# Expert rows u and v gathered together, with the halves of the v product on separate partitions

## The chip, the cores and the metric

The kernel runs on the 8 cores of one Trainium2 chip, the same program on each, with no exchange between cores during the run. The metric is the time on the device, in microseconds, of the slowest of the 8 cores.

## The reference

One layer of a decoder trunk in float32: 512 tokens of width 1024. First comes token mixing (two kinds of causal attention between an input and an output projection), then channel mixing by a PEER layer, which is where the change lies. For each token the PEER layer forms 8 queries (`PEER_HEADS`), scores them against two sets of 128 keys, picks the best 16 of the 16 x 16 sums of the two best lists, and so names 8 x 16 = 128 experts out of 16,384. Each expert is one row u and one row v of 1024 numbers:

```
u = peer_u[ids_c]
a = gelu(einsum('chkd,cd->chk', u, h_c))
w = g_c * a
out = einsum('chk,chkd->cd', w, peer_v[ids_c])
```

The result is normed over its 1024 elements, scaled by a gate and added to the residual: `x + gt2 * rmsnorm(y, g_post_ffn)`.

## The kernel before

Each core computes the output of its own 64 tokens (`OWN`). Keys and values of the attention are needed for all 512 tokens, so every core computes those in full; this, the modulation vectors and the output projection take the first half of the run.

The PEER stage works on 128 partitions: partition p below 64 holds token p with an even head, partition 64 + p the same token with an odd head. So 8 heads are 4 pairs (`PAIRS`), and 4 x 16 = 64 picks (`PICKS`) remain, each a column of 128 expert numbers in `ids`, one per partition. For pick n:

- GpSimd issues an indirect DMA that brings the 128 u rows (4 KB each, 512 KB) into slot n mod 8 of `u_rows` (L444), and one that brings the 128 v rows into slot n mod 10 of `v_rows` (L450). The loop at L453 issues u of pick n and then v of pick n - 2. The u gather first waits until the dot of pick n - 8 has been taken, the v gather until the matmuls of pick n - 10 are done.
- VectorE takes the dot of the u row with the token's h (L989), which leaves one number per partition.
- For a group of picks (`GROUPS`: fourteen groups of 4, then 2, 2, 2, 1, 1) ScalarE applies gelu (L631), and VectorE multiplies with the gate (L997) and spreads each weight on a 128 x 64 matrix `diag` with two diagonals (L1001), which also adds the two heads of a token.
- TensorE multiplies `diag` with the v rows in two matmuls of 512 columns (L1263), into partitions 0 to 63 of PSUM banks 0 and 1, accumulating over all 64 picks.

Each engine runs its own instruction stream in the written order, and semaphores join them. Between groups VectorE also chooses the experts of the later pairs (`choose`, after groups 1, 4 and 8): the gathers of picks 16, 32 and 48 wait for those. TensorE forms the queries of pair 2 ahead of group 0, and those of pair 3 ahead of group 2 (L1219). ScalarE copies them out behind the gelu of groups 0 and 5.

After the last matmul ScalarE squares and sums one bank at a time (L643), VectorE multiplies each bank with the gate row (L1019, L1022), adds the two sums (L1024), takes mean and inverse (L657, L658), ScalarE the root (L647), and VectorE scales and adds the residual, one half at a time (L1030). The two halves leave on the queues of ScalarE (L649) and SyncE (L353). The gate row and the residual row come from TensorE (L1242, L1247) and are copied out of PSUM by ScalarE (L622, L626), each as 64 partitions x 1024.

## Time and profile before

| what | value |
|---|---|
| median of 3 runs | 450.68 us (450.26 to 459.77) |
| profiled execution: its own time by the profile, the span of its slowest core | 446.1 us |
| spans of its 8 cores | 428.5 to 446.1 us |
| TensorE busy | 336.1 us (75%) |
| VectorE busy | 261.7 us (59%) |
| GpSimd busy | 156.9 us (35%) |
| ScalarE busy | 98.7 us (22%) |
| moved by DMA | 123.39 MB, mean 277 GB/s |

Shares are shares of the span of the slowest core. PE is TensorE's matmuls, PEld its weight loads, DVE VectorE, ACT ScalarE, POOL GpSimd, SP SyncE. Float32 matmuls are recorded twice per call of the program, so the 128 calls at L1263 stand as 256. The stage of the gathers covers the second half of the span: the first gather is issued between 206 and 214 us, depending on the core. What lies around the span in a timed run is the difference between the two times at the head of the table, 4.6 us.

### The profile page before, as it was taken

Reading aid. Unit: us, or ns where it says so; the run is one execution under the profiler, and the core shown is the slowest. Engines: PE = TensorE matmul, PEld = TensorE weight load, DVE = VectorE, ACT = ScalarE, POOL = GpSimd, SP = SyncE. Lnnn points to the kernel's source line nnn. Section 1 sums busy time; section 2 is a strip of 40 time slices with the busy share of each in tenths; the row PEclk is TensorE's granted clock in tenths of the full one; section 3 lists DMA queues with packets and bytes.
Section 4 is the critical chain, followed back from the end, with each engine's and each line's share of the span. In section 5 each row is a group of like instructions: output and inputs, shape, how many; then the busy total and the mean of one; then the engine's idle time right before and its main releaser. Section 6 shows DMA issues by size and latency. Waiting matters only on the chain.

```text
span 446.1 us, 3955 instructions; the slowest of 8 cores (428.5 to 446.1 us)
## 1 busy us (share of the span) xinstructions
PE 336.1 (75%) x1372; PEld 202.8 (45%) x1372; DVE 261.7 (59%) x591; ACT 98.7 (22%) x193; POOL 156.9 (35%) x186
## 2 busy tenths in 40 slices
PE   3437996999999999998700996899575719845874
PEld 1215884878888888836600735432121203211211
DVE  2599675358767897164620599853343497334462
ACT  4334452443233353021200310200000110000012
POOL 2076011001032000000674067177477337477400
PEclk9998999999999999998955999599789869969998
DMA  7995999988889748950599779399999989999951
GB/s 177 319 309 172 284 338 323 318 317 289 294 281 328 249 167 286 338 222 0 165 317 324 278 221 386 149 284 336 331 338 324 388 284 317 308 327 350 361 235 26
DMA packets 27364, 123.39 MB, mean 277 GB/s; under 512 B 3566, under 2 KB 3822, under 8 KB 21840
## 3 DMA queue, kind: packets, MB, share of 16 engines
q0 software_dynamic: 22288, 90.55, 60.6%
q1 hardware_dynamic: 4400, 31.90, 21.6%
q10 hardware_dynamic: 656, 0.69, 0.7%
q8 instruction: 11, 0.18, 0.2%
q14 instruction: 9, 0.07, 0.1%
HBM read 122.84 MB, written 0.29 MB: 276 GB/s over the span
## 4 chain that ended last, share of the span: by engine, by line
PE 43%; DMA 20%; issue 13%; DVE 11%; POOL 10%; another core or an unknown queue 1%; ACT 1%; SPq 0%; DVEq 0%; POOLq 0%
DMA u_rows<-in_peer_u,ids 8%; PE ps L1219 5%; POOL v_rows L450 5%; PE ps L1263 5%; POOL u_rows L444 5%; DMA a_raw<-in_w_ada 5%; PE ps L1039 4%; DMA v_rows<-in_peer_v,ids 4%; PE ps L1040 4%; PE ps L1041 4%; DVE a_raw L694 3%; PE ps L1137 3%; PE ps L1085 3%; DMA xt<-in_xt_in 3%; PE ps L1105 2%
## 5 line engine op out<-in xcount | busy, mean ns | idle before, releaser
L1263 PE MATMUL ps<-v_rows,diag 128*64 128x512 f32 x256 | 126.5, 651 | 42.4 <-DVE diag L1001 23.2
L989 DVE CUSTOM_DVE_ANT_0 u_rows<-u_rows,ps 128x1024 f32<-128x1024 f32 x64 | 76.7, 1219 | 70.9 <-DMA u_rows<-in_peer_u,ids 37.3
L1263 PEld LDWEIGHTS ps<-v_rows,diag 128*64 128x64 f32 x256 | 36.7, 150 | 130.0 <-issue 99.7
L444 POOL DMA_INDIRECT u_rows<-in_peer_u,ids x64 | 60.6, 947 | 84.3 <-DVE ids L971 49.2
L450 POOL DMA_INDIRECT v_rows<-in_peer_v,ids x64 | 60.8, 951 | 52.6 <-PE ps L1263 26.5
L694 DVE CUSTOM_DVE_ANT_0 a_raw<-a_raw,silu_row 128x1024 f32<-128x1024 f32 x48 | 60.2, 1285 | 10.4 <-DMA a_raw<-in_w_ada 10.4
L400 POOL DMA_DIRECT2D a_raw<-in_w_ada x16 | 8.8, 549 | 101.7 <-DVE mod_sum L694 101.7
L1039 PE MATMUL ps<-w_hi,ht_hi 128*128 128x512 f32 x64 | 27.5, 429 | 15.1 <-DVE ht_lo L723 7.6
L631 ACT ACTIVATE act_sb<-dots 128x4 f32<-128x4 f32 (+2 forms) x19 | 3.9, 205 | 146.1 <-issue 81.8
L718 DVE TENSOR_TENSOR w_lo<-w_raw,w_hi 128x1024 fp32r<-128x1024 f32 x16 | 20.7, 1296 | 18.3 <-ACT w_hi L496 18.3
L1219 PE MATMUL ps<-h,w_pq 128*128 128x64 f32 x192 | 24.2, 285 | 5.2 <-issue 5.2
L1040 PE MATMUL ps<-w_lo,ht_hi 128*128 128x512 f32 x64 | 26.8, 419 | 0.0
L1219 PEld LDWEIGHTS ps<-h,w_pq 128*128 128x128 f32 x192 | 23.8, 204 | 6.6 <-issue 6.6
L1041 PE MATMUL ps<-w_hi,ht_lo 128*128 128x512 f32 x64 | 26.5, 415 | 0.0
L1039 PE MATMUL ps<-ht_hi,w_hi 128*128 128x512 f32 x64 | 26.0, 406 | 0.0
L1041 PE MATMUL ps<-ht_hi,w_lo 128*128 128x512 f32 x64 | 25.0, 391 | 0.0
L1040 PE MATMUL ps<-ht_lo,w_hi 128*128 128x512 f32 x64 | 25.0, 390 | 0.0
L1039 PEld LDWEIGHTS ps<-w_hi,ht_hi 128*128 128x128 f32 x64 | 13.2, 206 | 19.3 <-DVE w_lo L718 8.7
L1247 PE MATMUL ps<-product,ones 128*64 128x512 f32 x4 | 3.3, 986 | 23.7 <-issue 23.7
L496 ACT ACTIVATE w_hi<-w_raw 128x1024 fp32r<-128x1024 f32 x16 | 16.8, 1053 | 13.1 <-PE ps L1041 13.0
L997 DVE TENSOR_TENSOR weight<-gate,act_sb 128x4 f32<-128x4 f32 (+2 forms) x19 | 3.1, 164 | 25.5 <-ACT act_sb L631 23.0
L1085 PE MATMUL ps<-h_own,w_raw 128*128 128x64 f32 x128 | 15.4, 273 | 0.0
(230 smaller groups left out, 447.5 us busy)
## 6 DMA issues: line engine op xcount, KB each, us to landing
a_raw<-in_w_ada POOLq DMA_DIRECT2D x16, 1024.0 KB, 7.3
a_raw<-in_w_ada SPq DMA_DIRECT2D x8, 1024.0 KB, 15.6
w_raw<-in_w_kq SPq DMA_DIRECT2D x8, 1024.0 KB, 10.6
w_pq<-in_w_pq SPq DMA_DIRECT2D x4, 2048.0 KB, 13.4
wo_sb<-in_w_o POOLq DMA_DIRECT2D x4, 1024.0 KB, 16.0
w_raw<-in_w_v SPq DMA_DIRECT2D x3, 1024.0 KB, 20.7
xt<-in_xt_in SPq DMA_DIRECT2D x4, 576.0 KB, 9.0
w_raw<-in_w_v SPq DMA_DIRECT2D x2, 512.0 KB, 15.4
```

What stands on the lines that cost most here:

```text
L444: pool.indirect_dma_start(u_rows[:, n % U_SLOTS, :], None, peer_u, bass.IndirectOffsetOnAxis(ap=ids[:, n:n + 1], axis=0)).then_inc(u_loade ...
L450: pool.indirect_dma_start(v_rows[:, n % V_SLOTS, :], None, peer_v, bass.IndirectOffsetOnAxis(ap=ids[:, n:n + 1], axis=0)).then_inc(v_loade ...
L496: act.activation(w_hi[:, s % SPLIT_SLOTS, :], w_raw[:, w % W_SLOTS, half * D:(half + 1) * D], ACT.Copy).then_inc(hi_done, 1)
L694: V.tensor_tensor_reduce(tile, tile, silu_row[:, :], 1.0, 0.0, ALU.mult, ALU.add, mod_sum[:, at // KD, at % KD:at % KD + 1]).then_inc(ada_ ...
L718: V.tensor_tensor(w_lo[:, s % SPLIT_SLOTS, :], w_raw[:, w % W_SLOTS, half * D:(half + 1) * D], w_hi[:, s % SPLIT_SLOTS, :].bitcast(F32), A ...
L989: V.tensor_tensor_reduce(u_rows[:, slot, :], u_rows[:, slot, :], ps[:, 5:7, :].rearrange("p a n -> p (a n)"), 1.0, 0.0, ALU.mult, ALU.add, ...
L1039: mm(dst, l_hi, r_hi, start=start, stop=False)
L1040: mm(dst, l_hi, r_lo, start=False, stop=False)
L1041: return mm(dst, l_lo, r_hi, start=False, stop=stop)
L1085: done = mm(ps[:, 2, 0:OWN], w_raw[:, w % W_SLOTS, D + k * P:D + (k + 1) * P], h_own[:, k, :], start=(k == 0), stop=(k == KD - 1))
L1219: done = mm(ps[:, 2, c * OWN:(c + 1) * OWN], w_pq_sb[j][:, k, c, :], h2[:, k, 0, :], start=(k == 0), stop=(k == KD - 1))
L1263: done = mm(ps[0:OWN, half, :], diag[:, g % DIAGS, e, :], v_rows[:, slot, half * HALF:(half + 1) * HALF], start=(n == 0), stop=(n == PICKS ...
```

## The change

The host puts each expert's u and v rows side by side in one table with rows of 8 KB. One indirect DMA per pick brings both into one of 11 joint slots, and a slot is refilled when the matmuls of its pick are done. The two v matmuls of a pick now write partitions 0 to 63 and 64 to 127 of one PSUM bank, so the final norm works on 128 x 512: one square, one product, one scaling, and a small matmul that adds the two halves' sums and hands them to all 128 partitions. Gate row and residual row are laid out alike. The joint slots take the place in SBUF of the second half of `held_ht`, of the raw and split weights, and of `xt` and `wo_sb`.

```diff
-A_SLOTS, W_SLOTS, SPLIT_SLOTS, U_SLOTS, V_SLOTS, SQ_SLOTS = 3, 3, 2, 8, 10, 4
+A_SLOTS, W_SLOTS, SPLIT_SLOTS, UV_SLOTS, SQ_SLOTS = 3, 3, 2, 11, 4
...
-        stacked = sb("stacked", [P, OWN])
+        halves = sb("halves", [P, 2, OWN])
+        stacked = halves[:, 0, :]
...
-        u_rows = sb("u_rows", [P, U_SLOTS, D])
+        w_pq1 = sb("w_pq1", [P, KD, 4, P])
+        with ExitStack() as s:
+            w_pq0 = sb("w_pq0", [P, KD, 4, P], F32, s)
+        uv_rows = sb("uv_rows", [P, UV_SLOTS, 2 * D])
...
-            sp.wait_ge(out_ready, 2)
-            sp.dma_start(out[:, HALF:], product[0:OWN, HALF:]).then_inc(out_stored, 16)
+            sp.wait_ge(out_ready, 1)
+            sp.dma_start(out[:, HALF:], product[OWN:, 0:HALF]).then_inc(out_stored, 16)
...
-            def gather_u(n):
+            def gather(n):
                 if n < TOPK and n % EARLY == 0:
                     pool.wait_ge(ids_ready, n // EARLY + 1)
                 elif n % TOPK == 0:
                     pool.wait_ge(ids_ready, n // TOPK + TOPK // EARLY)
-                if n >= U_SLOTS:
-                    pool.wait_ge(u_used, n - U_SLOTS + 1)
-                pool.indirect_dma_start(u_rows[:, n % U_SLOTS, :], None, peer_u,
-                                        bass.IndirectOffsetOnAxis(ap=ids[:, n:n + 1], axis=0)).then_inc(u_loaded[n % U_SLOTS], 16)
-
-            def gather_v(n):
-                if n >= V_SLOTS:
-                    pool.wait_ge(v_used, n - V_SLOTS + 1)
-                pool.indirect_dma_start(v_rows[:, n % V_SLOTS, :], None, peer_v,
-                                        bass.IndirectOffsetOnAxis(ap=ids[:, n:n + 1], axis=0)).then_inc(v_loaded[n % V_SLOTS], 16)
+                if n >= UV_SLOTS:
+                    pool.wait_ge(v_used, n - UV_SLOTS + 1)
+                pool.indirect_dma_start(uv_rows[:, n % UV_SLOTS, :], None, peer_uv,
+                                        bass.IndirectOffsetOnAxis(ap=ids[:, n:n + 1], axis=0)).then_inc(uv_loaded[n % UV_SLOTS], 16)
             for n in range(PICKS):
-                gather_u(n)
-                if n >= V_LAG:
-                    gather_v(n - V_LAG)
-            for n in range(PICKS - V_LAG, PICKS):
-                gather_v(n)
+                gather(n)
...
-            for half, bank in enumerate((3, 7)):
-                done = act.activation(gate2[:, half * HALF:(half + 1) * HALF], ps[0:OWN, bank, :], ACT.Copy)
-            done.then_inc(gate2_ready, 1)
+            act.activation(gate2[:, :], ps[:, 3, :], ACT.Copy).then_inc(gate2_ready, 1)
...
+            act.wait_ge(v_used, PICKS)
+            act.activation(y_sq[:, :, :].rearrange("p k t -> p (k t)"), ps[:, 0, :], ACT.Square, accum_out=last[:, 0:1]).then_inc(out_sq, 1)
             act.wait_ge(out_inv, 1)
-            act.activation(last[:, 3:4], last[:, 2:3], ACT.Sqrt).then_inc(out_rstd, 1)
+            act.activation(last[:, 2:3], last[:, 1:2], ACT.Sqrt).then_inc(out_rstd, 1)
...
-                    slot = n % U_SLOTS
-                    dve.wait_ge(u_loaded[slot], 16 * (n // U_SLOTS + 1))
-                    V.tensor_tensor_reduce(u_rows[:, slot, :], u_rows[:, slot, :], ps[:, 5:7, :].rearrange("p a n -> p (a n)"),
+                    slot = n % UV_SLOTS
+                    dve.wait_ge(uv_loaded[slot], 16 * (n // UV_SLOTS + 1))
+                    V.tensor_tensor_reduce(uv_rows[:, slot, 0:D], uv_rows[:, slot, 0:D], ps[:, 5:7, :].rearrange("p a n -> p (a n)"),
                                            1.0, 0.0, ALU.mult, ALU.add, dots[:, n:n + 1]).then_inc(u_used, 1)
...
+            dve.wait_ge(out_sq, 1)
+            steps.count(V.tensor_tensor(product[:, 0:HALF], ps[:, 0, :], gate2[:, :], ALU.mult))
+            dve.wait_ge(out_sum_mm, 1)
+            mean_and_inverse(last[:, 1:2], ps[:, 1, 0:1], D).then_inc(out_inv, 1)
             dve.wait_ge(x1_rows_out, 1)
             dve.wait_ge(out_rstd, 1)
+            V.scalar_tensor_tensor(product[:, 0:HALF], product[:, 0:HALF], last[:, 2:3], x1_rows[:, :], ALU.mult, ALU.add).then_inc(out_ready, 1)
...
-                        done = mm(ps[0:OWN, half, :], diag[:, g % DIAGS, e, :], v_rows[:, slot, half * HALF:(half + 1) * HALF],
-                                  start=(n == 0), stop=(n == PICKS - 1))
+                        done = mm(ps[half * OWN:(half + 1) * OWN, 0, :], diag[:, g % DIAGS, e, :],
+                                  uv_rows[:, slot, D + half * HALF:D + (half + 1) * HALF],
+                                  start=(n == 0), stop=(n == PICKS - 1), skip_group_check=True)
                     done.then_inc(v_used, 1)
+
+            pe.wait_ge(out_sq, 1)
+            mm(ps[:, 1, 0:1], halves[:, :, :].rearrange("p h t -> p (h t)"), last[:, 0:1], start=True, stop=True).then_inc(out_sum_mm, 1)
...
-        "peer_u": a["peer_u"][0],
-        "peer_v": a["peer_v"][0],
+        "peer_uv": np.concatenate([a["peer_u"][0], a["peer_v"][0]], axis=1),
```

## Rows read from the trace of the kernel before

**Rows 1.** Cores view: span and mean granted TensorE clock of two cores.
```profile
core 2: 438.0 us, clock 0.922
...
core 7: 446.1 us, clock 0.866
```

**Rows 2.** Page, chain that ended last: share of the span by engine.
```profile
PE 43%; DMA 20%; issue 13%; DVE 11%; POOL 10%; another core or an unknown queue 1%; ACT 1%; SPq 0%; DVEq 0%; POOLq 0%
```

**Rows 3.** Stages, core 1: us, busy by engine (count), granted clock, DMA share, GB/s.
```profile
290.00:320.00 30.00, 19.28 (x40) 5.55 (x38) 16.32 (x31) 0.78 (x4) 19.83 (x21) 0.89 1.00 329
```

**Rows 4.** DMA view, core 7, 300 to 340 us: packets moved, by size.
```profile
DMA packets 3609, 13.17 MB, mean 329 GB/s; under 512 B 398, under 2 KB 398, under 8 KB 3608
```

**Rows 5.** Stages, core 7, columns as in rows 3.
```profile
245.00:256.00 11.00, 8.68 (x32) 6.70 (x32) 2.13 (x13) 1.76 (x3) 0.00 (x0) 0.53 0.73 278
256.00:267.00 11.00, 11.00 (x27) 3.52 (x26) 10.46 (x37) 1.68 (x3) 7.91 (x9) 1.00 0.73 215
278.00:290.00 12.00, 10.51 (x39) 8.22 (x39) 7.40 (x31) 1.49 (x2) 0.00 (x0) 0.53 0.54 218
```

**Rows 6.** Timeline of TensorE, core 5: start, us, instructions, idle before them.
```profile
244.26 3.32 PE L1247 MATMUL ps<-product,ones 128*64 128x512 f32 x4 [23.73 <-issue]
```

**Rows 7.** Timeline, core 7: the first v matmuls, and one choice on VectorE.
```profile
253.18 14.96 PE L1263 MATMUL ps<-v_rows,diag 128*64 128x512 f32 x32
...
254.33 0.49 DVE L919 MAX8 top_v<-ps 128x8 f32<-128x128 f32 x2
...
263.19 0.26 DVE L978 TENSOR_SCALAR gate<-gate_exp,gate_sum 128x16 f32<-128x16 f32 x1
```

**Rows 8.** Tile views, core 7: durations ns (min/median/max), first and last start.
```profile
L444 POOL DMA_INDIRECT u_rows<-in_peer_u,ids x64: 941/945/1170, 214.2 to 415.4; - x64
L989 DVE CUSTOM_DVE_ANT_0 u_rows<-u_rows,ps x64: 1207/1221/1223, 220.5 to 433.0; 128x1024 f32<-128x1024 f32 x64
...
L450 POOL DMA_INDIRECT v_rows<-in_peer_v,ids x64: 939/945/1117, 218.0 to 422.6; - x64
```

**Rows 9.** DMA views, core 7, 60 to 70, 70 to 80, 80 to 90 us.
```profile
DMA packets 500, 3.66 MB, mean 366 GB/s; under 512 B 52, under 2 KB 52, under 8 KB 54
...
DMA packets 442, 3.13 MB, mean 313 GB/s; under 512 B 60, under 2 KB 60, under 8 KB 60
...
DMA packets 432, 3.17 MB, mean 317 GB/s; under 512 B 46, under 2 KB 46, under 8 KB 46
```

**Rows 10.** DMA view, core 7, 100 to 120 us: GB/s in 40 slices.
```profile
GB/s 0 0 0 0 66 197 131 344 410 442 426 361 442 459 393 360 377 377 311 295 279 246 344 344 426 410 426 442 410 410 410 410 426 66 33 33 33 229 16 115
```

**Rows 11.** DMA view, core 7, 430 to 440 us: GB/s in 40 slices.
```profile
GB/s 344 360 344 246 262 262 262 295 246 229 229 197 197 180 180 148 147 115 98 115 82 115 115 49 66 0 0 0 0 0 0 0 0 0 0 0 0 0 0 0
```

**Rows 12.** Timeline, core 7, the end.
```profile
425.50 1.22 DVE L989 CUSTOM_DVE_ANT_0 u_rows<-u_rows,ps 128x1024 f32<-128x1024 f32 x1 [0.97 <-DMA u_rows<-in_peer_u,ids]
...
432.96 1.22 DVE L989 CUSTOM_DVE_ANT_0 u_rows<-u_rows,ps 128x1024 f32<-128x1024 f32 x1 [0.56 <-DMA u_rows<-in_peer_u,ids]
434.22 5.36 PE L1263 MATMUL ps<-v_rows,diag 128*64 128x512 f32 x12 [0.47 <-DMA v_rows<-in_peer_v,ids]
434.65 0.22 DVE L1001 TENSOR_TENSOR diag<-stacked,weight 128x64 f32<-128x64 f32 x1
439.62 0.59 ACT L643 ACTIVATE y_sq<-ps 64x512 f32<-64x512 f32 x1 [3.68 <-PE ps L1263]
440.41 0.68 DVE L1022 TENSOR_TENSOR product<-ps,gate 64x512 f32<-64x512 f32 x1
441.31 0.15 DVE L657 TENSOR_SCALAR last<-last 64x1 f32<-64x1 f32 x1
442.00 1.41 DVE L1030 SCALAR_TENSOR_TENSOR product<-product,last,x_rows 64x512 f32<-64x512 f32 x2 [0.35 <-ACT last L647]
443.43 0.53 SPq L353 DMA_DIRECT2D out<-product  x1
```

**Rows 13.** Timeline, core 7, near the start: small matmuls, and PE's wait before them.
```profile
16.78 2.29 PE L1051 MATMUL ps<-ones,sq_sum 128*128 128x1 f32 x10 [7.54 <-DVE sq_sum L680]
```

More of the change, by code:

```diff
@@ L46 @@
 GROUPS = [4] * 14 + [2, 2, 2, 1, 1]
-V_LAG = 2
 DIAGS = 4
@@ L161, in build_layer @@
             ht_lo = sb("ht_lo", [P, KD, T], F32R, s)
-        with ExitStack() as s:
-            w_pq01 = [sb(f"w_pq{j}", [P, KD, 4, P], F32, s) for j in range(2)]
-        ctx.enter_context(nc.sbuf_tensor("held_ht", [P, 2 * KD * T], F32))
-        with ExitStack() as s:
             w_raw = sb("w_raw", [P, W_SLOTS, 2 * D], F32, s)
@@ L275, in build_layer @@
         pq_loaded = [sem(f"pq_loaded{j}") for j in range(PAIRS)]
-        u_loaded = [sem(f"u_loaded{i}") for i in range(U_SLOTS)]
-        v_loaded = [sem(f"v_loaded{i}") for i in range(V_SLOTS)]
+        uv_loaded = [sem(f"uv_loaded{i}") for i in range(UV_SLOTS)]
         pool_steps, act_steps, dve_steps = sem("pool_steps"), sem("act_steps"), sem("dve_steps")
@@ L620, in _ @@
             act.wait_ge(x1_rows_mm, 1)
[L621 to L623 removed]
+            act.activation(x1_rows[:, :], ps[:, 3, :], ACT.Copy).then_inc(x1_rows_out, 1)
             act.wait_ge(gate2_mm, 1)
[L625 to L627 removed]
+            act.activation(gate2[:, :], ps[:, 3, :], ACT.Copy).then_inc(gate2_ready, 1)
             for g, size in enumerate(GROUPS):
@@ L636, in _ @@
             act.activation(spare[:, 1:2], ones[:, 0:1], ACT.Sqrt)
-            for half in range(2):
-                if half == 0:
-                    act.wait_ge(v_used, PICKS)
-                else:
-                    act.wait_ge(out_sq, 2)
-                done = act.activation(y_sq[0:OWN, :, :].rearrange("p k t -> p (k t)"), ps[0:OWN, half, :], ACT.Square,
-                                      accum_out=last[:, half:half + 1])
-                done.then_inc(out_sq, 1)
+            act.wait_ge(v_used, PICKS)
+            act.activation(y_sq[:, :, :].rearrange("p k t -> p (k t)"), ps[:, 0, :], ACT.Square, accum_out=last[:, 0:1]).then_inc(out_sq, 1)
             act.wait_ge(out_inv, 1)
-            act.activation(last[:, 3:4], last[:, 2:3], ACT.Sqrt).then_inc(out_rstd, 1)
+            act.activation(last[:, 2:3], last[:, 1:2], ACT.Sqrt).then_inc(out_rstd, 1)
             act.wait_ge(out_ready, 1)
@@ L1241, in _ @@
             for k in range(KD):
-                done = mm(ps[0:OWN, 3 if k < 4 else 7, (k % 4) * P:(k % 4 + 1) * P], x1[:, k, :], ident[:, :], start=True, stop=True)
+                done = mm(ps[k // 4 * OWN:(k // 4 + 1) * OWN, 3, (k % 4) * P:(k % 4 + 1) * P], x1[:, k, :], ident[:, :], start=True, stop=True)
             done.then_inc(x1_rows_mm, 1)
@@ L1245, in _ @@
             pe.wait_ge(gate2_spread_ready, 1)
-            for half, bank in enumerate((3, 7)):
-                done = mm(ps[0:OWN, bank, :], ones[:, 0:OWN], gate2_spread[:, 4 * half:4 * half + 4, :].rearrange("p k j -> p (k j)"), start=True, stop=True)
+            for half in range(2):
+                done = mm(ps[half * OWN:(half + 1) * OWN, 3, :], ones[:, 0:OWN], gate2_spread[:, 4 * half:4 * half + 4, :].rearrange("p k j -> p (k j)"), start=True, stop=True)
             done.then_inc(gate2_mm, 1)
```

52 lines of the change are left out of this document (17 added, 35 removed).

## The prediction

> **What bounds the kernel now.** I read the cores view first: the slowest cores end at 446.1 us, others at 438.0 [rows 1]. The chain that ended last names TensorE with 43% and DMA with 20% [rows 2], but it is a mean over two halves of the run that have different limits. The change lies in the second half, so I read that half by stages. There core 1 keeps its DMA engines busy with a share of 1.00 at 329 GB/s, while TensorE works 19.28 us of 30, VectorE 16.32 and GpSimd 19.83 [rows 3]. The DMA view of the same time on core 7 gives 329 GB/s too, nearly all of it in packets of 4 KB [rows 4]. So the gathers bound this half: 64 picks x 2 x 512 KB are 67.1 MB, which at 329 GB/s take 204.0 us, or 3.19 us for a pick. On core 7 the first gather is issued at 214.2 us [rows 8] and the last bytes come at 436.25 us (25 slices of 0.25 us with traffic from 430 on) [rows 11]. That is 222 us, 18 more than the bytes need. In three stages the DMA share is 0.73, 0.73 and 0.54 [rows 5], and (0.27 + 0.27) x 11 + 0.46 x 12 = 11.5 us are lost there. The cause is on TensorE: on core 5 it stands 23.73 us with no releaser that the profile shows [rows 6], and on core 7 the first v matmuls come only at 253.18 us [rows 7], so all slots fill and GpSimd stands. Core 1 has nothing of this in its stage.
>
> **The change part by part.**
>
> *Bytes and rate.* The bytes stay the same, so only the rate can move this term. No row shows 8 KB rows gathered by index. The nearest are loads of weights, in rows of 8 KB, in stretches in which the engines are busy throughout: 366, 313 and 317 GB/s [rows 9]. The ends are 67.1 / 0.366 = 183.3 us (20.7 less than now) and 67.1 / 0.313 = 214.4 us (10.4 more). What a row costs apart from its bytes bounds it a second way. In the closing drain the dots of the last four picks come 2.49 us apart ((432.96 - 425.50) / 3) [rows 12]; an engine moves 16 rows of 4 KB in that time, 155 ns each. The 8 KB loads reach 410 GB/s for long and 442 at times [rows 10], which is 320 to 297 ns a row of 8 KB against 311 ns for two of 4 KB. Over 512 joint rows per engine that is between 4.6 us lost and 7.2 us gained, if the engine alone set the pace. It doesn't: at 329 GB/s an engine takes 199 ns for 4 KB, so what lies between 155 and 199 ns is a wait that row length need not touch. I take the mean of rows 9, (3.66 + 3.13 + 3.17) MB in 30 us = 332 GB/s: 202.1 us, **1.9 us less**.
>
> *Issue.* 64 gathers of 0.95 us [rows 8] go from GpSimd. They were hidden: it issued 1 MB in 2 x 0.95 us and some gaps, where the engines need 3.19 us. If that cover were gone, GpSimd would be the bound at 61 us in all, so it can't.
>
> *The ring of 11 slots.* The new wait is GpSimd's, before gather n + 11, for the matmuls of pick n; behind it stand all later gathers. Gather n + 11 comes in time if it is issued before gather n + 10 has landed, 10 x 3.19 = 31.9 us after pick n landed, less the run-up of 4.7 us (first gather 214.2, first dot 220.5, less 1.6 us for the 512 KB itself) [rows 8]: 27 us. The first pick of a group of four waits for three more landings (9.6 us), then from the start of a dot to the end of `diag` 1.9 us (432.96 to 434.87) and its two matmuls 1.8 us (5.36 / 3) [rows 12]: 13.3 us. Behind a choice, 254.33 to 263.45 [rows 7], it is at most 9.1 us more: 22.4 us. Both are under 27, so I cost the wait at nothing; the cover is 4.8 us at the tightest. The dot of pick 7, which the choice for pair 1 follows, now needs 8 joint gathers (8.4 MB) landed and not 14 half ones (7.3 MB), so that choice moves back by 3.2 us; gathers 0 to 15 last 51 us and hide it. On a core whose TensorE stalls, 11 MiB are in flight when GpSimd stops, where it was 13 u and 10 v gathers: 0.5 MB less, 1.6 us a stall, 0 to 3.2 us for two. I take 0, the value of a core like core 1, and keep 3.2 for the range.
>
> *The end of the gathers.* Before, the last u landed ahead of the last v, and TensorE worked off three picks from 434.22 to 439.58 [rows 12]. Now the last pick lands whole, at 436.25 if the rate stays; dot to `diag` 1.91 us and one pick's matmuls 1.79 us follow: 439.95. **0.4 us more.**
>
> *The final norm.* From the first square (439.62) to the second output's issue (443.43) it took 3.81 us [rows 12]. Now it is one square, 0.79 us; the product, 0.68 us on VectorE, beside which the summing matmul (two records of 0.23 us) [rows 13] is hidden; mean, inverse and root 0.69 us (441.31 to 442.00); one scaling, 0.71 us; then both outputs are issued together. With 0.04 us of handover 2.9 us: **0.9 us less**. If the matmul and its two semaphores took 1.2 us they would outlast the product, and 0.4 us would be left. The new waits hold nothing else: TensorE and SyncE have nothing queued behind theirs.
>
> *Edits at nothing.* GpSimd fills and masks 128 columns where it did 64, under 0.3 us near the start: TensorE's small matmuls at 16.78 us wait 7.54 us for VectorE's sums, and what the masks feed is done before [rows 13]. The gate and residual rows are copied by ScalarE in one piece, ahead of the first group; the stretch is DMA bound, and if it weren't, it would gain.
>
> *Sum.* -1.9 + 0.4 - 0.9 = -2.4 us: 446.1 us of span become 443.7. The median of the runs shown lies 4.6 us above that span; what is around the span I leave as it is, so 450.68 - 2.4 = **448.3 us**.
>
> The two halves' matmuls are recorded one after the other now, 5.36 us for three picks [rows 12]. The Trainium skill says, in "TensorEngine Tiling (Array Packing)", Tiling Modes, that tiles of the array on other columns work independently and at the same time, which would halve a pick's 1.79 us; no run here shows it yet. On rows this is a rival: with 0.9 us in place of 1.79 at the end, everything else being bound by DMA, 447.4 us.
>
> **The rivals.** *Long rows run faster.* All of rows 9 are 8 KB rows and one of them runs at 366 GB/s; drain and peak rate allow 7.2 us by engine cost alone. At 366 GB/s the sum is -20.7 - 0.5: 429.5 us; half way, 439. For it: engines wait 44 ns on every 4 KB row, and if that wait belongs to the row and not to the bytes, half of it goes. Against it: 313 and 317 stand beside the 366, below today's 329, and both cores 1 and 7 show the same 329, as a limit behind the engines would. The Trainium skill, in "DMA: Bandwidth & Descriptors", Bandwidth, advises transfers of 1 MiB and more and gives 341 GB/s for 1 MB; worked out from that, an estimate, the gathers would take 196.8 us and the kernel 443.0. The trace differs in that transfers of 512 KB, queued behind each other, already keep the engines at a share of 1.00 [rows 3].
>
> *The slot comes back late.* Place: GpSimd's wait for pick n's matmuls. A joint slot is held until TensorE is done with it, its u half included, so a stall of TensorE stops the u rows as well. It decides from 27 us between landing and release on. A stall as on core 5 (23.73 us) in the full ring makes 13.3 + 23.7 = 37 us, so 10 us of idle DMA more than the forecast counts, with 3.2 us from the smaller ring: 461.5 us, slower. For it: rows 5 and 6. Against it: the slots of v made the same stop before.
>
> *8 KB rows gather worse.* At 313 GB/s the term is +10.4: 460.6 us.
>
> *The change doesn't do what it says*: if each 8 KB row went as two packets of 4 KB, only the tail would be left, -0.5: 450.2 us, within the forecast.
>
> **How the numbers follow.** Forecast 0.60 (of it 0.25 with overlapping halves), long rows faster 0.26, slot late 0.09, 8 KB rows worse 0.05. About 2% (9 us) is what a measurement of this kernel can tell from no change. The forecast's own range is 445 us (7.2 us on the rate would be the edge, half of it is taken) to 453 (+3.2 and no gain in rate). The first rival is spread from 429.5 to 442, and about three quarters of it lie above 433; the two that lose time lie above 460. Between 433 and 455 stand 0.60 + 0.20; 0.06 below and 0.14 above are left out. Below 441.7 lies most of the first rival, 0.24; above 459.7 most of those two, 0.13; 0.63 remain within 2%.
>
> **What would show it.** Right: 64 gathers of 1 MB, packets of 8 KB, a DMA share of 1.00 at 325 to 340 GB/s in the stages of rows 3; no wait of GpSimd for TensorE on a core that doesn't stall; the tail from the last square to the last issue near 2.9 us. Wrong: a rate above 345 or below 318 GB/s at a share of 1.00; or a share well under 1 between 290 and 400 us, with GpSimd waiting for the v matmuls. Whether the two halves overlap shows in the time of one pick's matmuls, 1.8 or 0.9 us.

## The result, and the profile after

The changed kernel takes 428.72 us (median of 4 runs, 428.26 to 429.24), the kernel before 450.47 in the same comparison; the ratio is 0.950 with a 95% interval of 0.943 to 0.957. That is 21.8 us faster, where 2.4 us were forecast, and below the range. Its profiled execution took 429.24 us with a span of 427.4 us, so 1.84 us lie around a span.

The comparison behind the ratio leaves out executions in which one die trails the other; in the kernels below that issue more than 64 gathers one die trails in most executions, so their medians are over all of them and the cores are told by die.

Cores view, after, the slowest core and the medians of the two dies (span, granted clock):

```profile
core 5: 427.4 us, clock 0.860
...
die 0 (median of its cores): 423.1 us, clock 0.836
die 1 (median of its cores): 424.2 us, clock 0.847
```

The page of after: packets, the queue of the gathers, the chain that ended last, and two of the costliest groups (busy us, mean ns, idle before and what ended most of it).

```profile
DMA packets 18147, 123.38 MB, mean 289 GB/s; under 512 B 2542, under 2 KB 2798, under 8 KB 4432
...
q0 software_dynamic: 13072, 90.55, 63.5%
...
DMA 42%; PE 35%; DVE 15%; issue 4%; POOL 2%; ACT 1%; SPq 0%; POOLq 0%; DVEq 0%
...
L1228 PE MATMUL ps<-uv_rows,diag 128*64 128x512 f32 x256 | 89.5, 861 | 97.7 <-DVE diag L976 97.7
...
L439 POOL DMA_INDIRECT uv_rows<-in_peer_uv,ids x64 | 60.6, 947 | 174.1 <-PE ps L1228 111.9
```

In the chain DMA and TensorE have changed places: 42% and 35%, against 20% and 43% [rows 2]. Stages of after, core 5 (us, busy by engine with count, granted clock, DMA share, GB/s), and its DMA view from 300 to 340 us:

```profile
245.00:256.00 11.00, 10.54 (x55) 6.04 (x56) 10.41 (x44) 2.73 (x4) 2.34 (x3) 0.74 0.98 331
256.00:267.00 11.00, 7.08 (x47) 4.35 (x46) 7.28 (x14) 0.21 (x1) 5.21 (x6) 1.00 1.00 337
...
278.00:290.00 12.00, 6.12 (x16) 1.60 (x16) 9.45 (x41) 2.88 (x5) 2.95 (x5) 0.72 0.98 337
290.00:320.00 30.00, 11.65 (x36) 3.48 (x36) 17.58 (x34) 0.97 (x4) 8.54 (x9) 0.76 1.00 336
...
DMA packets 1847, 13.44 MB, mean 336 GB/s; under 512 B 208, under 2 KB 208, under 8 KB 208
```

Two things are to be seen. The bytes now run at 336 GB/s in packets of 8 KB, half as many as before, where they ran at 329 [rows 4]. And the DMA share is 0.98 to 1.00 in the three stages in which the slowest core had 0.73, 0.73 and 0.54 [rows 5]. The tile view of core 5 gives the length of the stage (durations in ns, first and last start):

```profile
L439 POOL DMA_INDIRECT uv_rows<-in_peer_uv,ids x64: 939/945/1033, 212.5 to 397.5; - x64
L964 DVE CUSTOM_DVE_ANT_0 uv_rows<-uv_rows,ps x64: 1211/1220/1222, 220.0 to 418.3; 128x1024 f32<-128x1024 f32 x64
```

From the first gather to the start of the last dot it is 205.8 us; before it was 218.8 [rows 8], -13.0. The first gather comes 1.7 us earlier (212.5 for 214.2). From the last dot to the end it is 9.1 us for 13.1 (446.1 - 433.0), of which most was the last v rows' landing. Together -18.7 us, the difference of the spans. The other 3 us of the 21.8 lie between executions: the profiled one of before was a quick one of its kind (446.1 + 1.84 = 447.9, the median is 450.5).

The end of after, timeline of core 5:

```profile
418.30 1.22 DVE L964 CUSTOM_DVE_ANT_0 uv_rows<-uv_rows,ps 128x1024 f32<-128x1024 f32 x1 [0.36 <-DMA uv_rows<-in_peer_uv,ids]
...
420.27 1.08 PE L1228 MATMUL ps<-uv_rows,diag 128*64 128x512 f32 x4 [1.19 <-DVE diag L976]
...
421.40 0.60 ACT L620 ACTIVATE y_sq<-ps 128x512 f32<-128x512 f32 x1
...
422.14 0.38 PE L1234 MATMUL ps<-last,halves 128*128 128x1 f32 x2 [0.79 <-ACT y_sq L620]
422.19 0.69 DVE L991 TENSOR_TENSOR product<-ps,gate 128x512 f32<-128x512 f32 x1 [1.97 <-ACT y_sq L620]
...
423.49 0.75 DVE L996 SCALAR_TENSOR_TENSOR product<-product,last,x_rows 128x512 f32<-128x512 f32 x1 [0.35 <-ACT last L622]
424.27 0.53 SPq L348 DMA_DIRECT2D out<-product  x1
```

One pick's matmuls take 1.08 us where three took 5.36 [rows 12], and from the square to the issue of the outputs it is 2.87 us for 3.81.

### The profile page after: what moved, and what is told of

It reads as the page before. It is cut to its first block, busy times and chain, and to the rows that moved or that the text cites. A ratio compares the mean times of both kernels' runs of the same rounds, so it can differ in the third digit from the quotient of the medians.

```text
span 427.4 us, 3887 instructions; the slowest of 8 cores (418.8 to 427.4 us)
## 1 busy us (share of the span) xinstructions
PE 295.5 (69%) x1374; PEld 188.0 (44%) x1374; DVE 261.0 (61%) x588; ACT 96.9 (23%) x189; POOL 96.2 (23%) x122
## 4 chain that ended last, share of the span: by engine, by line
DMA 42%; PE 35%; DVE 15%; issue 4%; POOL 2%; ACT 1%; SPq 0%; POOLq 0%; DVEq 0%
DMA uv_rows<-in_peer_uv,ids 34%; DMA a_raw<-in_w_ada 5%; PE ps L1004 4%; PE ps L1006 4%; PE ps L1005 4%; PE ps L1228 3%; DVE a_raw L669 3%; PE ps L1050 3%; PE ps L1102 3%; DVE uv_rows L964 3%; DMA xt<-in_xt_in 3%; POOL uv_rows L439 2%; PE ps L1070 2%; PE ps L1090 2%; PE ps L1080 2%
## 5 line engine op out<-in xcount | busy, mean ns | idle before, releaser
L1228 PE MATMUL ps<-uv_rows,diag 128*64 128x512 f32 x256 | 89.5, 861 | 97.7 <-DVE diag L976 97.7
L964 DVE CUSTOM_DVE_ANT_0 uv_rows<-uv_rows,ps 128x1024 f32<-128x1024 f32 x64 | 77.4, 1220 | 83.8 <-DMA uv_rows<-in_peer_uv,ids 83.7
L439 POOL DMA_INDIRECT uv_rows<-in_peer_uv,ids x64 | 60.6, 947 | 174.1 <-PE ps L1228 111.9
L1228 PEld LDWEIGHTS ps<-uv_rows,diag 128*64 128x64 f32 x256 | 23.8, 196 | 161.2 <-DVE diag L976 113.2
L693 DVE TENSOR_TENSOR w_lo<-w_raw,w_hi 128x1024 fp32r<-128x1024 f32 x16 | 20.7, 1296 | 14.9 <-ACT w_hi L481 14.9
L1005 PE MATMUL ps<-w_lo,ht_hi 128*128 128x512 f32 x64 | 27.9, 436 | 0.0
L1184 PEld LDWEIGHTS ps<-h,w_pq 128*128 128x128 f32 x192 | 21.7, 192 | 0.8 <-issue 0.8
L1184 PE MATMUL ps<-h,w_pq 128*128 128x64 f32 x192 | 21.9, 275 | 0.0
L1050 PEld LDWEIGHTS ps<-h_own,w_raw 128*128 128x128 f32 x128 | 15.4, 195 | 0.2
L1006 PEld LDWEIGHTS ps<-w_hi,ht_lo 128*128 128x128 f32 x64 | 14.0, 218 | 3.1
L1005 PEld LDWEIGHTS ps<-w_lo,ht_hi 128*128 128x128 f32 x64 | 13.9, 217 | 2.8
```

What stands on the lines that cost most here:

```text
L439: pool.indirect_dma_start(uv_rows[:, n % UV_SLOTS, :], None, peer_uv, bass.IndirectOffsetOnAxis(ap=ids[:, n:n + 1], axis=0)).then_inc(uv_l ...
L693: V.tensor_tensor(w_lo[:, s % SPLIT_SLOTS, :], w_raw[:, w % W_SLOTS, half * D:(half + 1) * D], w_hi[:, s % SPLIT_SLOTS, :].bitcast(F32), A ...
L964: V.tensor_tensor_reduce(uv_rows[:, slot, 0:D], uv_rows[:, slot, 0:D], ps[:, 5:7, :].rearrange("p a n -> p (a n)"), 1.0, 0.0, ALU.mult, AL ...
L1005: mm(dst, l_hi, r_lo, start=False, stop=False)
L1006: return mm(dst, l_lo, r_hi, start=False, stop=stop)
L1050: done = mm(ps[:, 2, 0:OWN], w_raw[:, w % W_SLOTS, D + k * P:D + (k + 1) * P], h_own[:, k, :], start=(k == 0), stop=(k == KD - 1))
```

## The experiments

Where an engine is idle and the profile names nothing that released it, it writes "issue". On TensorE after 205 us the two dies of the kernel before differ in just that. TensorE's waits, before, core 7 and then core 1 (waiting line, what ended it, us in total, times, longest):

```profile
PE ps L1263 <- issue: 29.7, 9, 10.4
PE ps L1219 <- issue: 21.9, 13, 2.7
PE ps L1247 <- issue: 4.7, 1, 4.7
PE ps L1263 <- DVE diag L1001: 4.0, 1, 4.0
```
```profile
PE ps L1263 <- DVE diag L1001: 50.7, 12, 6.1
PE ps L1263 <- DMA v_rows<-in_peer_v,ids: 5.4, 7, 1.5
```

56 us on core 7, none on core 1; all four cores of die 1 have such time, none of die 0. But not all of it is lost. On the cores that have it, records of releases are missing too: the trace of core 7 holds 1961 records of DMA landings, that of core 1 has 3233 for the same program. So an ordinary wait can lose its name. Core 7, the longest of those waits:

```profile
366.32 0.48 DVE L1001 TENSOR_TENSOR diag<-stacked,weight 128x256 f32<-128x256 f32 x1
...
366.86 1.12 PE L1263 MATMUL ps<-v_rows,diag 128*64 128x512 f32 x1 [10.35 <-issue]
```

The 10.35 us end 0.06 us behind the `diag` that the matmuls need: it is the wait that core 1 shows by its name. The wait at L1247 is an ordinary one too: its matmuls need ScalarE's copy of the residual row (L622) and start 0.05 us behind it. That holds for the 23.73 us of rows 6 as well. What is late there is the copy. Core 5, TensorE and ScalarE:

```profile
218.57 1.96 PE L1242 MATMUL ps<-ident,x 128*64 128x128 f32 x16
...
243.14 1.07 ACT L622 ACTIVATE x_rows<-ps 64x512 f32<-64x512 f32 x2 [22.94 <-issue]
```

ScalarE starts it 22.94 us after its last work and 22.6 us after the end of the matmuls that it copies. It doesn't wait for instructions to be loaded: from 220 to 245 us only the gathers' queue moves anything (2183 packets), and no instruction queue.

So I call stands only the time by which work starts later than everything that it needs: TensorE's waits at the queries (L1219), where single matmuls come up to 2.7 us apart, and the delay of ScalarE's two copies, of the residual row and the gate row. Together that is 17 to 28 us on the cores of die 1 (27 on core 7) and nothing on die 0. After, it is 2.5 to 9.5 us, on die 0, most on core 3. What the stands cost is read best from the stage itself, from the first gather to the last dot: before, it takes 217.0 us on die 1 and 210.3 on die 0 (medians of the cores). So the question was which part of the change takes the stands away, and what the length of rows is worth beside that.

**1. Two gathers into the joint slots.** The kernel after, with u and v in two tables again.

```diff
-                pool.indirect_dma_start(uv_rows[:, n % UV_SLOTS, :], None, peer_uv,
-                                        bass.IndirectOffsetOnAxis(ap=ids[:, n:n + 1], axis=0)).then_inc(uv_loaded[n % UV_SLOTS], 16)
+                for half, rows in enumerate((peer_u, peer_v)):
+                    pool.indirect_dma_start(uv_rows[:, n % UV_SLOTS, half * D:(half + 1) * D], None, rows,
+                                            bass.IndirectOffsetOnAxis(ap=ids[:, n:n + 1], axis=0)).then_inc(uv_loaded[n % UV_SLOTS], 16)
```

> The changed kernel, but with two gathers of 4 KB rows per pick, from the two separate tables, into the same 11 joint slots; v halves, norm and slot waits stay as changed. Theory of the rows (8 KB rows carry the gain: the rate rises from 329 to 338 GB/s and TensorE's stalls go): rate 329 and stalls on some cores are back, 445 to 450 us. Theory of the ring (11 joint slots keep the engines fed): it stays at 428 to 432 us, DMA share near 1.00. Theory of TensorE (halves that overlap give the slots back sooner): 430 to 436 us, rate 329, no stalls.

455.32 us (6 runs, 450.60 to 462.54; before in the same call 450.95). The whole gain is gone. It is die 0 that stands here; core 3, TensorE's waits, then core 7 of the other die in the stage of rows 3:

```profile
PE ps L1229 <- issue: 51.4, 8, 11.5
PE ps L1229 <- DVE diag L977: 28.6, 3, 24.0
PE ps L1213 <- issue: 14.9, 1, 14.9
PE ps L1185 <- issue: 14.5, 10, 2.6
```
```profile
290.00:320.00 30.00, 14.46 (x44) 4.48 (x46) 21.48 (x66) 3.85 (x8) 16.48 (x17) 0.73 1.01 332
```

The 14.9 us at L1213 end at 234.06 us, behind ScalarE's copy, which comes at 233.41 us, 14.18 us after its last work, though the matmuls that it copies ended at 219.2. GpSimd meanwhile issues an unbroken run of 22 gathers, 1.21 us apart, from 213.66 to 240.2. With the queries (L1185) and a copy of the gate row that is 7.6 us late, core 3 stands for 36 us in all, the other cores of die 0 for 23 to 30. The line of the v matmuls (51.4 us) is again waits for `diag`. The slowest core of die 1, without stands, ends at 435.9, that of die 0 at 448.8.

**2. The gather alone.** The kernel before, with the joint table, one gather per pick and 11 slots; the v matmuls and the final norm as before.

```diff
-                        done = mm(ps[0:OWN, half, :], diag[:, g % DIAGS, e, :], v_rows[:, slot, half * HALF:(half + 1) * HALF],
+                        done = mm(ps[0:OWN, half, :], diag[:, g % DIAGS, e, :], uv_rows[:, slot, D + half * HALF:D + (half + 1) * HALF],
```

> The kernel before with the joint table, one gather of 8 KB rows per pick and the 11 joint slots alone; the v matmuls write two banks on partitions 0 to 63 and the final norm is the old one. Rows: all but the tail's gain, 430 to 432 us, rate 338. Ring: the same 430 to 432. TensorE: 444 to 450, as its matmuls take 1.8 us a pick again.

432.29 us (4 runs, 430.50 to 433.08), 18.7 less than before. Core 1 keeps TensorE busy 19.39 us of 30 and still has

```profile
290.00:320.00 30.00, 19.39 (x42) 5.75 (x40) 18.36 (x40) 2.37 (x6) 9.92 (x11) 0.89 0.99 344
```

Stands are 1.6 to 9.2 us, on die 0, as few as in the kernel after. So the joint gather with its ring of slots brings nearly all; 3.6 us are left for the halves and the norm (432.29 - 428.72, from two comparisons).

**3. The halves and the norm alone.** The kernel before, with 8 + 10 slots of 4 KB rows and the new matmuls and norm.

```diff
-                        done = mm(ps[0:OWN, half, :], diag[:, g % DIAGS, e, :], v_rows[:, slot, half * HALF:(half + 1) * HALF],
-                                  start=(n == 0), stop=(n == PICKS - 1))
+                        done = mm(ps[half * OWN:(half + 1) * OWN, 0, :], diag[:, g % DIAGS, e, :], v_rows[:, slot, half * HALF:(half + 1) * HALF],
+                                  start=(n == 0), stop=(n == PICKS - 1), skip_group_check=True)
```

> The kernel before with the v halves on separate partitions and the new final norm alone; 4 KB rows in 8 + 10 slots. Rows and ring: 447 to 449 us, only the norm's 0.9 us and about 0.9 us of the last picks' matmuls gained, stalls as before. TensorE: 430 to 436 us, the slots come back in time.

449.43 us (6 runs, 445.00 to 469.27; before 450.95): 1.5 us, less than the runs tell apart. Faster matmuls don't take the stands away (18 to 34 us on die 0); core 1 in one stage:

```profile
256.00:267.00 11.00, 11.00 (x46) 6.47 (x47) 5.58 (x32) 1.76 (x3) 3.48 (x4) 0.66 0.19 51
```

**4. 4 KB rows next to each other.** The joint table read as 32768 rows, two gathers per pick.

```diff
+                steps.after(V.tensor_scalar(ids2[:, 0, at], ids[:, at], 1, None, ALU.logical_shift_left))
+                V.tensor_scalar(ids2[:, 1, at], ids2[:, 0, at], 1, None, ALU.bitwise_or).then_inc(ids_ready, 1)
...
+                for half in range(2):
+                    pool.indirect_dma_start(uv_rows[:, n % UV_SLOTS, half * D:(half + 1) * D], None, peer_uv,
+                                            bass.IndirectOffsetOnAxis(ap=ids2[:, half, n:n + 1], axis=0)).then_inc(uv_loaded[n % UV_SLOTS], 16)
```

> The joint table is read as 32768 rows of 4 KB, u and v of an expert next to each other; each pick takes two gathers of 4 KB rows (ids doubled, and doubled plus one) into the two halves of its joint slot. Packets 4 KB long, 128 gathers, but the same 8 KB of memory per expert as with one gather. Packet theory (a 4 KB packet costs more per byte, and so many of them make one die stand): 449 to 456 us, TensorE idle <-issue for 40 us or more on the cores of one die. Count theory (128 gathers issued by GpSimd instead of 64 do it): the same, 449 to 456. Place theory (two rows next to each other are read faster than two in different tables): 428 to 434 and no such idle time.

452.41 us (6 runs, 448.88 to 485.79; before 452.31), 22 to 38 us of stands on the cores of die 0, none on die 1. Where the rows lie in memory isn't it. Open between packet length and the number of gathers.

**5. Long packets in twice as many gathers.** 64 partitions each.

```diff
+                for half in range(2):
+                    pool.indirect_dma_start(uv_rows[half * OWN:(half + 1) * OWN, n % UV_SLOTS, :], None, peer_uv,
+                                            bass.IndirectOffsetOnAxis(ap=ids[0:OWN, n:n + 1], axis=0)).then_inc(uv_loaded[n % UV_SLOTS], 16)
```

> Rows of 8 KB, but two gathers per pick, each of 64 partitions; both take the rows of the first 64 partitions' picks, so the second half of a slot holds copies and the result is not the layer's. 128 gathers, 8192 long packets. Packet theory: 428 to 434 us, no idle <-issue on TensorE beyond 5 us, DMA share 0.98 or more in each stage. Count theory: 449 to 456 us with the idle time on one die as with 4 KB rows. Place theory: 428 to 434.

528.00 us (4 runs, 526.51 to 532.04), as neither theory said: the transfers themselves are slow, at a full DMA share. Core 0, one stage:

```profile
290.00:320.00 30.00, 11.77 (x32) 3.15 (x32) 16.62 (x55) 3.17 (x5) 14.29 (x16) 0.67 1.02 230
```

The time can't decide, but die 0 has stands, 15 to 36 us, with packets of 8 KB. That speaks against the packet theory. They cost nothing that shows: the stage is no longer on die 0 than on die 1.

**6. Rows of 16 KB.** 32 gathers, each for two picks.

```diff
+                pool.indirect_dma_start(uv_rows[:, n % UV_SLOTS:n % UV_SLOTS + 2, :].rearrange("p s d -> p (s d)"), None, peer_uv,
+                                        bass.IndirectOffsetOnAxis(ap=ids[:, n:n + 1], axis=0)).then_inc(uv_loaded[n % UV_SLOTS // 2], 16)
```

> The joint table is read as 8192 rows of 16 KB, two experts in a row; one gather fills the slots of two picks, 32 gathers in all, into 10 slots; the rows are not those that were picked (the row number is made from the same two keys with 63 for 128), the bytes are the same. Packet theory with a fixed cost per packet (mean 196 ns for 4 KB and 385 ns for 8 KB, so some 7 ns fixed): the gathers take 2 us less again, 425 to 428 us. If 8 KB rows already run at the limit of the memory: 428 to 431 us. If 16 KB rows gather worse, or a slot of two picks comes back too late: over 433 us.

426.17 us (5 runs, 425.58 to 428.02), 2.5 us under the kernel after; stands are 1.6 to 2.1 us, on die 0. DMA view of core 5, 300 to 340 us:

```profile
DMA packets 944, 13.86 MB, mean 347 GB/s; under 512 B 98, under 2 KB 98, under 8 KB 98
```

So the rate goes 329, 336, 347 GB/s with rows of 4, 8 and 16 KB: longer packets are worth some 2 to 3% each time they double, and no more.

**7. A short ring of 4 KB rows.** As 1, with 6 slots in use.

```diff
-A_SLOTS, W_SLOTS, SPLIT_SLOTS, UV_SLOTS, SQ_SLOTS = 3, 3, 2, 11, 4
+A_SLOTS, W_SLOTS, SPLIT_SLOTS, UV_SLOTS, SQ_SLOTS = 3, 3, 2, 6, 4
```

> As the kernel with two gathers of 4 KB rows per pick from separate tables, with 6 joint slots in use for 11, so at most 12 gathers are under way for 22. If the stands of one die come from the number of transfers that are queued: they go, and the time is 436 to 444 us (4 KB rows at 329 GB/s without stands). If they come from the number of packets that are moved: they stay, 449 to 456 us. If 6 slots are too few to keep the DMA engines fed: shares under 0.95 on the cores without stands, and over 456 us.

479.63 us (6 runs, 473.06 to 491.42): six slots starve the engines, with shares of 0.80 to 0.87 from 320 to 380 us, also on the die without stands. Stands are fewer, 8 to 15 us on die 0. As the ring runs dry, this can't show whether the depth of the queue is the cause. GpSimd's gathers come in runs of 9.4 us for the most part here, the longest of 12; the next run tries shorter ones.

**8 and 9. Pauses for GpSimd.** Runs of gathers broken up, and the same kernel without.

```diff
             for n in range(PICKS):
                 gather(n)
+                if n % 4 == 3:
+                    steps.after(nc.gpsimd.memset(uv_rows[:, UV_SLOTS, :], 0.0))
```

> 4 KB rows, two gathers per pick from separate tables, 10 joint slots; after every fourth pick (eight gathers) GpSimd clears an unused slot and waits for that, some 2 us, so that it never issues more than eight gathers (about 9.5 us) in a row. Burst theory (a long unbroken run of gathers on GpSimd makes the engines of one die stand; in the runs so far the stands begin 4 to 8 us into runs of 12 us or more and are missing beside runs under 10 us): TensorE's idle time <-issue falls under 10 us on every core, DMA share 0.97 or more on all, and the time is 433 to 438 us, what is left over the joint kernel being the rate of 4 KB rows (331 against 339 GB/s, some 5 us). Packet theory (4 KB packets themselves make one die stand): 448 to 456 us, 40 us or more of such idle time on one die.

> The same without the pauses: two gathers of 4 KB rows per pick, 10 joint slots. Both theories: 448 to 456 us, with 40 us or more of idle time <-issue on TensorE on the cores of one die. If it is under 440 us the pauses are not what the paced kernel gains by.

459.03 us with pauses (6 runs, 443.34 to 461.89) and 464.28 without (6 runs, 456.72 to 478.83; before 454.73). The two quickest executions with pauses took 443.34 and 443.68 us, still above the 433 to 438 expected. No run of gathers is longer than 9.9 us now. Core 1 with pauses, TensorE's waits:

```profile
PE ps L1231 <- issue: 48.7, 6, 11.3
PE ps L1231 <- DVE diag L979: 39.2, 8, 9.9
PE ps L1215 <- issue: 5.4, 1, 5.4
```

The first line is waits for `diag` again, the last a wait for ScalarE's copy. Stands are 3 to 10 us on the cores of die 0, against 21 to 33 without pauses. The time of the profiled execution with pauses (458.44 us) is lost ahead of the gathers: cores 2 and 3 issue their first only at 228.1 and 230.2 us. Core 3:

```profile
80.00:120.00 40.00, 40.00 (x182) 32.27 (x181) 23.34 (x42) 16.17 (x28) 1.62 (x3) 0.81 0.91 292
```

It was granted 0.81 of the clock there, core 5 of the same run 1.00. In the stage of the gathers nothing is left of the dies' difference: 216.2 us on die 0 and 216.9 on die 1 with pauses, 234.3 and 218.2 without (medians of the cores). So with 128 gathers in short runs the die loses nothing in this trace, and the theory of long unbroken runs holds up, on one trace of each kernel. Against it stands experiment 7, where runs of 8 behind a first of 12 leave die 0 still 10 us behind, with a ring that runs dry.

**10. 112 and 16 partitions.** Long packets, 128 gathers, the second one small.

```diff
+                for rows in (slice(0, 112), slice(112, P)):
+                    pool.indirect_dma_start(uv_rows[rows, n % UV_SLOTS, :], None, peer_uv,
+                                            bass.IndirectOffsetOnAxis(ap=ids[0:rows.stop - rows.start, n:n + 1], axis=0)).then_inc(uv_loaded[n % UV_SLOTS], 16)
```

> Rows of 8 KB, two gathers per pick: one of 112 partitions and one of 16, whose rows are those picked for the first 16 partitions, so the last 16 partitions of a slot are not the layer's. 128 gathers, as many long packets as in the joint kernel. Burst theory: GpSimd's runs of gathers get as long as with 4 KB rows (22 at the start), so one die shows TensorE idle <-issue of 10 us or more per core, and if the transfers keep their speed the time is 436 to 450 us. Packet theory: no stands, 428 to 434 us. If, as with the two gathers of 64 partitions, the transfers themselves get slow (230 GB/s there), the time says little and the stands alone count.

505.13 us (6 runs, 493.64 to 521.40). Transfers are slow again (core 4, 320 to 350 us: share 1.02, 272 GB/s), and die 0 stands for 26 to 35 us, with long packets. The stands come with the 128 gathers, whatever the packets; the clean case is the next.

**11. A tiny gather behind each.** The joint kernel, and 16 rows of 64 bytes more per pick.

```diff
+                pool.indirect_dma_start(uv_rows[0:16, UV_SLOTS, n * 16:(n + 1) * 16], None, peer_uv.rearrange("e (k d) -> (e k) d", d=16),
+                                        bass.IndirectOffsetOnAxis(ap=ids[0:16, n:n + 1], axis=0)).then_inc(uv_loaded[n % UV_SLOTS], 16)
```

> The joint kernel (8 KB rows, 10 slots) with a second, tiny gather behind each: 16 rows of 64 bytes of the same table into an unused slot; the wait of a pick counts both. The bytes moved and the long packets are those of the joint kernel, the gathers are 128. Count theory (so many gathers issued by GpSimd make one die stand, whatever they move): TensorE idle <-issue of 20 us or more on each core of one die, none on the other, 440 to 456 us. Packet theory: no stands, 429 to 434 us. If the tiny gathers hold up the long ones behind them: no stands, but DMA shares under 0.95 and over 434 us.

457.25 us (6 runs, 453.43 to 465.12; before 449.64). 64 KB of extra rows cost all of the gain and more. Cores view, and TensorE's waits on core 5:

```profile
core 0: 425.9 us, clock 0.865
...
core 7: 451.6 us, clock 0.798
die 0 (median of its cores): 426.6 us, clock 0.851
die 1 (median of its cores): 444.6 us, clock 0.814
```
```profile
PE ps L1230 <- issue: 54.3, 9, 8.8
PE ps L1230 <- DVE diag L978: 28.2, 3, 24.3
PE ps L1214 <- issue: 18.7, 1, 18.7
PE ps L1186 <- issue: 12.1, 7, 2.6
```

Die 0 runs the same 128 gathers without stands and ends 3 us behind the kernel after. So the tiny gathers as such cost little; the stands of the other die (26 to 33 us) cost 18 us at the median of its cores (444.6 - 426.6).

**12. A busy GpSimd.** The joint kernel with a memset of 1024 elements after each gather.

```diff
                 gather(n)
+                steps.after(nc.gpsimd.memset(uv_rows[:, UV_SLOTS, 0:D], 0.0))
```

> The joint kernel (8 KB rows, 10 slots) with GpSimd clearing 1024 elements of an unused slot after each gather, some 1.1 us, and waiting for that: GpSimd is as busy as with 128 gathers, but issues 64. If it is GpSimd's being busy that makes a die stand: idle time <-issue of 20 us or more on one die and 440 us or more. If it is the issuing of gathers: under 10 us of it on every core and 428 to 433 us, which also tells what the eleventh slot is worth.

428.11 us (4 runs, 427.90 to 428.44), no stands. GpSimd on core 5 is as busy as with 128 gathers:

```profile
L444 POOL MEMSET uv_rows<- 128x1024 f32 x64 | 61.8, 965 | 0.1
L439 POOL DMA_INDIRECT uv_rows<-in_peer_uv,ids x64 | 61.2, 956 | 114.2 <-DVE ids L947 48.7 <-PE ps L1229 43.8 <-POOL uv_rows L444 13.7
```

Being busy is not it, and the eleventh slot is worth nothing that can be measured. The memsets also keep the gathers apart, so that no two follow each other.

**13. A tiny plain DMA behind each gather.**

```diff
+                pool.dma_start(uv_rows[0:16, UV_SLOTS, n * 16:(n + 1) * 16], peer_uv[16 * n:16 * n + 16, 0:16]).then_inc(uv_loaded[n % UV_SLOTS], 16)
```

> As the kernel with tiny gathers, but the second transfer of a pick is a plain DMA that GpSimd issues, 16 rows of 64 bytes at a fixed place of the table, with no index read. If any DMA that GpSimd issues counts: TensorE idle <-issue of 20 us or more on each core of one die, 440 to 458 us, as with tiny gathers (457.3). If it is the gather by index that counts: under 10 us of it, and 428 to 433 us.

449.93 us (6 runs, 447.86 to 451.40), which by the number expected would mean that any DMA counts; the trace says otherwise. On this chip, where the kernel before took 470.53, die 1 loses its time ahead of the gathers. Core 5, from 80 to 120 us and in the gathers' stage, and its tile view:

```profile
80.00:120.00 40.00, 40.00 (x182) 32.26 (x181) 23.85 (x43) 16.19 (x28) 2.11 (x4) 0.81 0.84 289
290.00:350.00 60.00, 30.14 (x84) 8.33 (x80) 33.81 (x86) 4.06 (x9) 30.05 (x40) 0.67 0.99 335
...
L439 POOL DMA_INDIRECT uv_rows<-in_peer_uv,ids x64: 980/983/1178, 231.2 to 420.1; - x64
...
L965 DVE CUSTOM_DVE_ANT_0 uv_rows<-uv_rows,ps x64: 1215/1221/1222, 239.6 to 436.9; 128x1024 f32<-128x1024 f32 x64
```

From 80 to 120 us it was granted 0.81 of the clock where core 1 of the same run had 1.00, and its first gather comes at 231.2 us. From there to the last dot it is 205.7 us, as in the kernel after (205.8), with no stand on any core. So 64 plain DMAs of GpSimd bring no stands. They also part the gathers, which in 11 followed each other with 0.27 us between them; 11 and 13 differ in both.

**14. 96 gathers.** As 11, for every second pick.

```diff
+                if n % 2:
+                    pool.indirect_dma_start(uv_rows[0:16, UV_SLOTS, n * 16:(n + 1) * 16], None, peer_uv.rearrange("e (k d) -> (e k) d", d=16),
+                                            bass.IndirectOffsetOnAxis(ap=ids[0:16, n:n + 1], axis=0)).then_inc(uv_loaded[n % UV_SLOTS], 16)
```

> As the kernel with tiny gathers, but only every second pick has one: 96 gathers. If each gather adds its part to the stands: half of what 64 tiny gathers added to 428 us, 438 to 446 us. If there is a density below which nothing stands (the ring's refills come in groups of four picks, now six gathers): 428 to 433 us. If 96 are as bad as 128: 450 us or more.

448.59 us (5 runs, 434.44 to 456.11), on the chip of 13, whose time says little for the reason told there. By the trace die 1 stands for 8 to 23 us, against 26 to 33 with 128 gathers and at most 9.5 with 64. So 96 gathers, in runs of up to 21, already bring stands back; how steeply they grow the runs don't settle.

All runs side by side, by the profiled execution. The longest run is the most gathers that GpSimd issues on any core with less than 0.6 us between them. Stands, as above, are those of the cores of the one die that has any. The stage is from the first gather to the last dot, as the median of each die's cores, die 0 and then die 1; the die with stands is in bold.

| experiment | gathers by index | longest run | row length | median us | stands, us | stage, us |
|---|---|---|---|---|---|---|
| before | 128 | 29 | 4 KB | 450.47 | 17 to 28 | 210.3, **217.0** |
| after | 64 | 11 | 8 KB | 428.72 | 2.5 to 9.5 | **202.5**, 203.8 |
| 1 | 128 | 32 | 4 KB | 455.32 | 23 to 36 | **220.8**, 214.2 |
| 2 | 64 | 11 | 8 KB | 432.29 | 1.6 to 9.2 | **201.6**, 201.6 |
| 3 | 128 | 29 | 4 KB | 449.43 | 18 to 34 | **213.9**, 209.0 |
| 4 | 128 | 30 | 4 KB | 452.41 | 22 to 38 | **222.7**, 208.9 |
| 5 | 128 of 64 partitions | 30 | 8 KB | 528.00 | 15 to 36 | **292.6**, 298.4 |
| 6 | 32 | 5 | 16 KB | 426.17 | 1.6 to 2.1 | **200.0**, 201.4 |
| 7 | 128 | 12 | 4 KB | 479.63 | 8 to 15 | **249.0**, 238.7 |
| 8 | 128, pauses | 8 | 4 KB | 459.03 | 3 to 10 | **216.2**, 216.9 |
| 9 | 128 | 28 | 4 KB | 464.28 | 21 to 33 | **234.3**, 218.2 |
| 10 | 128 of 112 or 16 partitions | 30 | 8 KB | 505.13 | 26 to 35 | **265.1**, 255.1 |
| 11 | 64 and 64 tiny | 31 | 8 KB | 457.25 | 26 to 33 | 205.2, **222.7** |
| 12 | 64, memsets | 1 | 8 KB | 428.11 | 0 | 201.8, 202.4 |
| 13 | 64, and 64 plain DMAs | 1 | 8 KB | 449.93 | 0 | 203.4, 205.7 |
| 14 | 64 and 32 tiny | 21 | 8 KB | 448.59 | 8 to 23 | 202.5, **206.3** |

Stands grow with the longest unbroken run of gathers: none with runs of 1, up to 2 us with 5, up to 10 with 8 and 11, up to 15 with 12, up to 23 with 21 and up to 38 above that. The number of gathers alone doesn't order the experiments: 128 in runs of up to 8 stand no longer than 64 in runs of up to 11. But only experiments 7 and 8 keep 128 gathers and shorten the runs, and on the other die a run of 31 passes without any stand (core 0 in experiment 11).

## Why the prediction was wrong

*What bounds the stage*: right. The gathers did, and do: a DMA share of 1.00.

*Stalls costed at nothing*: this step failed, and it holds most of the miss. I put rows 6 and 7 down to TensorE, left the 11.5 us of rows 5 as they were, and took 0 for a stall, with 3.2 us in the range. But in rows 6 TensorE only waits for ScalarE's copy, and the time belongs to the gathers: TensorE and ScalarE of one die stand while GpSimd issues 128 gathers by index in long unbroken runs, and far less with 64 (experiments 11, 12 and 13 hold bytes, packets and GpSimd's load apart). Whether it is their number or that they follow each other without a pause is not fully shown; experiment 8 speaks for the second. The sign was there before: the dies of one program differ, by 7 us in the stage. I had looked for a cause in the core's own instructions and costed 64 fewer gathers by GpSimd's free time alone. The size: from the first gather to the last bytes it was 222 us on core 7, and on core 5 of after it is 205.8 us to the last dot, which starts as the last rows land. Of these 16.2 us the rate explains 5.5 (below), so 10.7 are left for the stands. Two other figures lie around it: the slowest cores of the two dies differ by 446.1 - 438.0 = 8.1 us before [rows 1], and by 448.8 - 435.9 = 12.9 us in experiment 1.

*The rate*: right in kind, too small. 335 to 339 GB/s (300 to 400 us, all cores) in place of 329, so 204.0 - 198.5 = 5.5 us (67.1 MB at 338) where 1.9 were taken; the ends of 183 and 214 us held. The mean of the weight loads was a poor stand-in; why is not shown. Without stands, the slowest core with 4 KB rows (435.9, experiment 1) lies 8.5 us behind that of the kernel after; 5.5 of these are the rate, 3 I can't assign.

*The ring*: right. The DMA share stays at 0.98 to 1.00, landing comes 28.0 us after issue at most. But GpSimd does wait for TensorE, 111.9 us in 33 waits, which I had ruled out on a core without stalls: it is what a full ring looks like, and at that DMA share it costs nothing.

*The end and the norm*: 2.87 us against 2.9 worked out. That the halves overlap was left to a rival of 0.25: one pick takes 1.08 us, at a granted clock of 1.00 as for the 1.79 us before. The Trainium skill's rule in "TensorEngine Tiling (Array Packing)", Tiling Modes, that tiles on other columns work at the same time, is what the trace agrees with (1.08 us against 1.79).

*What lies around the span*: 1.84 us, not 4.6. The rest of the 4.6 was one execution standing beside the median of others.

*The rivals.* "Long rows run faster" named 429.5 us and the time came out there, but for another reason: it needed 366 GB/s, and the rate is 338. "The slot comes back late" lost its ground with the stands. "8 KB rows gather worse" and "doesn't do what it says" are out by the packets and the rate.

Open remain the mechanism by which gathers make engines of a whole die stand, why of one die only (die 1 in the profile of before, die 0 in experiment 1), whether their number or their following each other does it, and how it grows between 64 and 128. Open too is what the missing records mean: they are missing on the die that stands and in the stage of the gathers. Spans and clocks stand for every execution, so all were recorded, and no run shows whether the engines stand without that.

## What to carry to other kernels

Count the indirect gathers as a cost of their own, apart from their bytes: lay tables out so that one index brings all that belongs to it, and where that can't be done, try pauses between short runs of gathers (experiment 8). When engines are idle with no releaser named, compare the dies and cores of the same program before looking for the cause in the instructions that stand; what differs only by die is not in the code. Check a wait without a name against the end of the work that it needs before you count it as lost. And measure what lies around the span from an execution that has both numbers.
